# A hybrid decoder block on 8 cores: weights laid out by the host, a front in units of 512 columns, both diagonal masks on VectorE, late loads issued singly

**Profiler page.** One profiled execution on the slowest core, in us unless ns is written; L12 is line 12 of the kernel. 1 busy time (PEld: TensorE's weight loads), 2 busy tenths in 40 slices (PEclk: granted clock), 3 DMA queues, 4 the chain that ended last, 5 costly groups with the idle time before them and its releaser, 6 DMA issues.

```text
span 3256.7 us, 62973 instructions; the slowest of 8 cores (3223.2 to 3256.7 us)
## 1 busy us (share of the span) xinstructions
PE 2842.2 (87%) x23526; PEld 1571.3 (48%) x23526; DVE 1392.8 (43%) x3505; ACT 1620.7 (50%) x2066; POOL 726.1 (22%) x1087
## 2 busy tenths in 40 slices
PE   3998889858796688888989899898699999999998
PEld 1555666636454344444545555554244444444443
DVE  3873444424684846555353533523222221222222
ACT  2558989959464535566767778783011001101100
POOL 2664443121221513223131221210000000000000
PEclk9999999979898798999999999998899999999999
DMA  6325787090223223323131312113754444433432
GB/s 139 134 94 57 71 77 80 12 57 12 63 89 72 70 91 112 125 72 123 59 116 59 116 41 80 74 50 143 193 162 162 150 143 154 167 129 131 162 137 90
DMA packets 190118, 331.15 MB, mean 102 GB/s; under 512 B 103297, under 2 KB 126082, under 8 KB 184578
## 3 DMA queue, kind: packets, MB, share of 16 engines
q1 hardware_dynamic: 80610, 271.19, 24.6%
q0 software_dynamic: 109216, 55.94, 13.8%
HBM read 307.53 MB, written 76.55 MB: 118 GB/s over the span
## 4 chain that ended last, share of the span: by engine, by line
PE 69%; DVE 12%; issue 8%; ACT 6%; DMA 3%; POOL 1%; SPq 1%; DVEq 1%; ACTq 0%; POOLq 0%
PE pair L1680 18%; PE pair L1692 9%; PE pair L1429 7%; PE pair L1386 6%; PE pair L816 4%; ACT arena L585 4%; PE pair L459 4%; PE pair L1414 4%; PE pair L531 3%; PE pair L1439 3%; PE pair L1456 3%; PE pair L493 2%; ACT arena L1488 1%; DVE arena L1546 1%; DVE arena L1523 1%
## 5 line engine op out<-in xcount | busy, mean ns | idle before, releaser
L1488 ACT ACTIVATE arena<-pair 128x1024 bf16<-128x1024 f32 (+2 forms) x744 | 732.9, 1004 | 365.9 <-PE pair L1386 224.1
L1680 PE MATMUL pair<-arena 128*128 128x512 bf16 x2816 | 612.4, 380 | 23.2 <-DMA arena<-wgu_s 23.2
L585 ACT ACTIVATE arena<-pair 128x1024 bf16<-128x1024 f32 (+1 forms) x544 | 491.5, 1074 | 71.8 <-PE pair L493 71.1
L1699 ACT ACTIVATE arena<-pair 128x512 f32<-128x512 f32 x176 | 105.1, 597 | 789.4 <-PE pair L1680 789.4
L1680 PEld LDWEIGHTS pair<-arena 128*128 128x128 bf16 x2816 | 276.1, 98 | 358.1 <-issue 28.5
L1414 PEld LDWEIGHTS pair<-arena 128*128 128x128 bf16 x5808 | 287.7, 101 | 225.9 <-issue 101.3
L1414 PE MATMUL pair<-arena 128*128 128x65 bf16 (+1 forms) x5808 | 320.9, 199 | 61.8 <-DVE arena L1546 45.7
L531 PE MATMUL pair<-arena 128*128 128x129 bf16 x4224 | 301.4, 224 | 70.0 <-POOL arena L370 52.6
L1386 PE MATMUL pair<-arena 128*128 128x512 bf16 (+3 forms) x1152 | 322.5, 367 | 12.5 <-DVE arena L1539 7.6
L1714 DVE TENSOR_TENSOR arena<-arena,pair 128x512 bf16<-128x512 f32 x176 | 121.0, 688 | 489.1 <-ACT arena L1699 489.1
L531 PEld LDWEIGHTS pair<-arena 128*128 128x128 bf16 x4224 | 251.1, 99 | 131.5 <-issue 131.1
(11 more groups left out here) (183 smaller groups left out, 3260.1 us busy)
## 6 DMA issues: line engine op xcount, KB each, us to landing
arena<-wgu_s SPq DMA_DIRECT2D x176, 512.0 KB, 3.6
arena<-wm_s SPq DMA_DIRECT2D x64, 768.0 KB, 4.3
arena<-x SPq DMA_DIRECT2D x64, 512.0 KB, 5.5
arena<-xTn_s SPq DMA_DIRECT2D x16, 1024.0 KB, 7.1
h_s<-arena SPq DMA_DIRECT2D x32, 512.0 KB, 2.6
arena<-h_s SPq DMA_DIRECT2D x32, 512.0 KB, 4.5
y<-arena POOLq DMA_DIRECT2D x32, 512.0 KB, 3.0
xTn_s<-arena SPq DMA_DIRECT2D x8, 1024.0 KB, 4.7
```

What stands on the lines that cost most here:

```text
L585: h.activation(out=pbuf[n % NP].rearrange("p (s q) -> p s q", s=2)[:, :, 0:w], in_=src.rearrange("p (s q) -> p s q", s=2)[:, :, 0:w], func ...
L1488: h.activation(out=dst, in_=src, func=AF.Exp, scale=0.125)._wait_ge(qk_pe, s["e"] + 1).then_inc(ex_a, 1)
L1680: ins = h.matmul(bk(4 + 2 * (j % 2) + i), wr[J % 4][:, i, k, :], hT[G % 2][:, k, :], start=k == 0, stop=k == 7, skip_group_check=True)
```

**Old kernel.**

| what | value |
|---|---|
| time, median of 3 runs | 3248.36 us (3244.94 to 3567.15) |
| profiled execution, its time | 3258.22 us |
| its span, slowest core (all cores) | 3256.7 us (3223.2 to 3256.7) |
| TensorE matmul busy | 2842.2 us (87%) |
| ScalarE busy | 1620.7 us (50%) |
| VectorE busy | 1392.8 us (43%) |
| GpSimd busy | 726.1 us (22%) |
| granted TensorE clock, slowest core | 0.951 |
| DMA packets, all / under 512 B | 190118 / 103297 |
| chain that ended last | PE 69%, DVE 12%, issue 8%, ACT 6%, DMA 3% |

**Reference program.**

```python
# per batch element: SEQ 4096, D_MODEL 1024, HEAD_DIM 64, D_FF 2816
u = rms_norm(x, attn_norm_g)
dq, dk, dv, nq, kc, vc, ks, vs, kw, vw, ngate, mgate = split(u @ w_in)   # 512, 512, 512, 512, 6x128, 24, 2048
dq, dk = apply_rope(dq), apply_rope(dk)                # 4 heads, 2 components of 64 each
# mixer A, differential attention
p = softmax(where(kpos <= qpos, dq @ dk.T * 64**-0.5, -1e30))            # both components
y_a = (p[0] - lam * p[1]) @ dv                         # values 128 wide
y_a = rms_norm(y_a, diff_subln_g) * (1 - lam_init) @ w_branch_a
# mixer B, NSA: keys compressed (two-layer MLP on windows of 32 + cmp_pe), selected, sliding window
y_b = (g0 * o_cmp + g1 * o_sel + g2 * o_win) @ w_branch_b
h = x + (sigmoid(mg0) * y_a + sigmoid(mg1) * y_b) @ w_out
v = rms_norm(h, ffn_norm_g)
h = h + (silu(v @ w_gate) * (v @ w_up)) @ w_down
return rms_norm(h, final_norm_g)
```

**Change tried.** The host puts the weights, the positions and the compression's position embeddings into the order in which they lie on the chip, one contiguous run for each partition, so that the 32 casts for wm_s become 8, and the 44 for wgu_s become 22. On GpSimd the three weight blocks of the front are issued one by one with other work between, and on SyncE the second tile of x goes ahead of the positions. The first eight tiles (four before) run block by block. Rotation, transposition and the copy after it go by units of 512 columns, not by pairs of units. Both components' diagonal masks are on VectorE. The normalisation of a finished query block, which took all its instructions in two slots, is cut into four parts that are put into slots with at most two of them. The weights of NSA and of the compression are loaded in 4 and 11 single issues, one in each fourth slot, as are the casts.

```diff
-    units = [(t, i) for i in range(3) for t in range(4)] + [(t, i) for t in range(4, NT) for i in range(3)]
+    units = [(t, i) for i in range(3) for t in range(8)] + [(t, i) for t in range(8, NT) for i in range(3)]
+    nu = len(units)
     upos = {u: n for n, u in enumerate(units)}
     ropes = [u for u in units if u[1] < 2]
     rpos = {u: n for n, u in enumerate(ropes)}
+    rope_at = {upos[u]: r for u, r in rpos.items()}
     ring = (2, 3, 6, 7)
+    tr_at = {}
+    for t in range(2, NT):
+        n = t - 2 if t < 8 else 12 + t if t < 12 else 3 * (t - 4)
+        tr_at.setdefault(n, []).append(t)
...
-    tok = [cv.t(BF16, 1024) for _ in range(4)]
+    tok = [cv.t(BF16, 512) for _ in range(4)]
...
-    post_at = {}
-    used = -1
-    for k in range(nk):
-        used = max(ev_of[k] + 1, used + 1)
-        post_at[used] = k
-    yan_at = {}
-    used = -1
-    for s, k in sorted(post_at.items()):
-        used = max(s + 2, used + 1)
-        yan_at[used] = k
...
+    part_at = {}
+    part_of = {}
+    todo = []
+    s = 0
+    while len(part_of) < 4 * nk:
+        if s - 1 in ev_at:
+            todo += [(ev_at[s - 1], i) for i in range(4)]
+        n = 0
+        while todo and n < (1 if s in ev_at or s in mask_at else 2):
+            k, i = todo[0]
+            if n and i != 1 and len(todo) < 5:
+                break
+            if i == 3 and part_of[k, 2] > s - 2 and len(todo) < 5:
+                break
+            todo.pop(0)
+            part_at.setdefault(s, []).append((k, i))
+            part_of[k, i] = s
+            n += 1
+        s += 1
...
-        for i, c0 in enumerate((C_DQ, C_DK, C_DV)):
-            h.dma_start(out=W[:, i], in_=c.w_in_d[:, c0:c0 + 512].rearrange("(k p) c -> p k c", p=128)).then_inc(w_ld[i], 16)
         h.memset(dv_all[:, :, :, 128:129], 1.0).then_inc(one_p, 1)
+        h.dma_start(out=W[:, 0], in_=c.wdq_d[0]).then_inc(w_ld[0], 16)
...
-            for r in (2 * s - 2, 2 * s - 1):
-                if r < 0:
+            if n - 1 in rope_at:
+                r = rope_at[n - 1]
+                h.wait_ge(rope_v, 3 * (r + 1))
+                wait_pos(h, qt_pe, r - 3)
+                h.tensor_tensor(out=tok[r % 4], in0=ra[r % 2], in1=rb[r % 2], op=ALU.add).then_inc(add_p, 1)
+        h.wait_ge(tri_ld, 16)
+        qm = qg = qn = qc = 0
+        for n in range(nslots):
+            if n % 4 == 1:
+                h.wait_ge(ex_a, max([e + 1 for e in range(ns) if spos[e] <= n - 1], default=0))
+                if n > spos[2 * nh] + 8 and qn < 4:
+                    if qn == 0:
+                        h.wait_ge(pv_pe, 2 * nh)
+                    nsa_weights(c, h, qn)
+                    qn += 1
+                elif n > spos[3 * nh] + 8 and qc < 11:
+                    if qc == 0:
+                        h.wait_ge(pv_pe, 3 * nh)
+                    cmp_weights(c, h, qc)
+                    qc += 1
+                elif qm < 8:
+                    h.dma_start(out=c.wm_s[qm], in_=c.wmg_d[qm]).then_inc(c.wm_ld, 16)
+                    qm += 1
+                elif qg < 22:
+                    h.dma_start(out=c.wgu_s[qg], in_=c.wgu_d[qg]).then_inc(c.wgu_ld, 16)
+                    qg += 1
+            for k, i in part_at.get(n, []):
+                if i != 2:
                     continue
-                t, i = ropes[r]
-                h.wait_ge(rope_v, 3 * (r + 1))
-                wait_pos(h, qt_pe, t - 3)
-                h.tensor_tensor(out=tok[t % 4][:, 512 * i:512 * i + 512], in0=ra[r % 2], in1=rb[r % 2], op=ALU.add).then_inc(add_p, 1)
-
-        def cast_wm(q):
-            dc, i = divmod(q, 4)
-            if i < 2:
-                src = c.w_in_d[:, C_MG + i * 1024 + dc * 128:C_MG + i * 1024 + (dc + 1) * 128]
-                dst = c.wm_s[dc, :, 8 * i:8 * i + 8]
-            else:
-                src = (c.wa_d, c.wb_d)[i - 2][:, dc * 128:(dc + 1) * 128]
-                dst = c.wm_s[dc, :, 16 + 4 * (i - 2):20 + 4 * (i - 2)]
-            h.dma_start(out=dst, in_=src.rearrange("(k p) c -> p k c", p=128)).then_inc(c.wm_ld, 16)
-
-        def cast_wgu(q):
-            j, i = divmod(q, 2)
-            wsrc = (c.wg_d, c.wu_d)[i]
-            h.dma_start(out=c.wgu_s[j, :, i], in_=wsrc[:, j * 128:(j + 1) * 128].rearrange("(k p) c -> p k c", p=128)).then_inc(c.wgu_ld, 16)
-
-        h.wait_ge(tri_ld, 16)
-        qm = qg = 0
-        for n in range(nslots):
-            if n == spos[2 * nh] + 6:
-                h.wait_ge(pv_pe, 2 * nh)
-                nsa_weights(c, h)
-            if n == spos[3 * nh] + 6:
-                h.wait_ge(pv_pe, 3 * nh)
-                cmp_weights(c, h)
-            if n in mask_at:
-                k = mask_at[n]
-                m = diag_n[k]
-                P = pbuf[m % NP][:, 0:512].rearrange("p (b q) -> p b q", b=4)[:, 0:3:2, :]
-                h.wait_ge(ex_a, m + 1)
-                h.tensor_tensor(out=P, in0=P, in1=c.tri[:, 0:1, :].broadcast_to([128, 2, 128]), op=ALU.mult).then_inc(mask_p, 1)
-            elif n % 6 == 5 and qg < 44:
-                h.wait_ge(ex_a, max(e for e in spos if spos[e] <= n - 1) + 1)
-                cast_wgu(qg)
-                qg += 1
-            elif n % 6 == 2 and qm < 32:
-                cast_wm(qm)
-                qm += 1
-            if n in post_at:
-                k = post_at[n]
                 b = k % 2
                 h.wait_ge(post_v, 8 * (k + 1))
                 h.tensor_scalar(out=sst[b][:, 2:4], in0=sst[b][:, 0:2], scalar1=1.0 / 128, scalar2=EPS, op0=ALU.mult, op1=ALU.add).then_inc(prs_p, 1)
                 h.wait_ge(prs_p, 2 * k + 1)
                 h.tensor_tensor(out=sst[b][:, 4:6], in0=sst[b][:, 2:4], in1=c.mhalf[:, 0:2], op=ALU.pow).then_inc(prs_p, 1)
-        for q in range(qg, 44):
-            cast_wgu(q)
-        for q in range(qm, 32):
-            cast_wm(q)
+        assert (qn, qc, qm, qg) == (4, 11, 8, 22)
...
     def sync(h):
         h.dma_start(out=xt[0], in_=c.x_d[0:128, :]).then_inc(x_ld[0], 16)
         h.dma_start(out=c.gffn_b[:], in_=c.attn_g_d.partition_broadcast(128)).then_inc(gat_ld, 16)
-        h.dma_start(out=pos_i, in_=c.pos_d.rearrange("(t p) o -> p (t o)", p=128)).then_inc(pos_ld, 16)
+        h.dma_start(out=xt[1], in_=c.x_d[128:256, :]).then_inc(x_ld[1], 16)
+        h.dma_start(out=pos_i, in_=c.pos_d).then_inc(pos_ld, 16)
         h.dma_start(out=invf_b, in_=c.invf_d.partition_broadcast(128)).then_inc(pos_ld, 16)
-        for t in range(1, 4):
+        for t in range(2, 4):
             h.dma_start(out=xt[t], in_=c.x_d[t * 128:(t + 1) * 128, :]).then_inc(x_ld[t], 16)
-        h.dma_start(out=lam_sb, in_=c.lam_d).then_inc(lam_ld, 16)
-        h.dma_start(out=c.g08[:], in_=c.subg_d.partition_broadcast(128)).then_inc(cst_ld, 16)
         for tt in range(4, NT + 4):
             if tt < NT:
                 h.wait_ge(xs_v, tt - 3)
                 h.dma_start(out=xt[tt % 4], in_=c.x_d[tt * 128:(tt + 1) * 128, :]).then_inc(x_ld[tt % 4], 16)
+            if tt == 16:
+                h.dma_start(out=lam_sb, in_=c.lam_d).then_inc(lam_ld, 16)
+                h.dma_start(out=c.g08[:], in_=c.subg_d.partition_broadcast(128)).then_inc(cst_ld, 16)
...
-        for t in range(4):
-            xtr(t)
-        for n, (t, i) in enumerate(units):
-            if n % 3 == 0 and 4 + n // 3 < NT:
-                xtr(4 + n // 3)
-            if n % 3 == 1 and n >= 7:
-                qktr(n // 3 - 2)
-            if n % 4 == 0 or n >= 12:
+        xtr(0)
+        xtr(1)
+        for n in range(nu + 5):
+            for t in tr_at.get(n, []):
+                xtr(t)
+            if n - 4 in rope_at:
+                r = rope_at[n - 4]
+                h.wait_ge(add_p, r + 1)
+                wait_pos(h, qc_a, r - 1)
+                for hd in range(4):
+                    ins = h.transpose(bkb(4 + r % 2)[:, hd * 128:(hd + 1) * 128], tok[r % 4][:, 128 * hd:128 * hd + 128], c.ident_bf[:])
+                ins.then_inc(qt_pe, 1)
+            if n >= nu:
+                continue
+            t, i = units[n]
+            if n % 8 == 0 and n < 24:
                 h.wait_ge(w_ld[i], 16)
             h.wait_ge(xgc_a, t + 1)
...
-                    h.wait_ge(mask_p, k + 1)
-                    h.wait_ge(mask_v, k + 1)
+                    h.wait_ge(mask_v, 2 * (k + 1))
...
                 h.wait_ge(xTn_st[g % 2], 16 * (g // 2))
-                h.wait_ge(pj_pe, 12 * (g - 1))
+                h.wait_ge(pj_pe, 20 if t == 8 else 24 if t == 12 else 12 * (g - 1))
...
+        for n in range(-4, nu + 6):
+            for t in tr_at.get(n + 4, []):
+                square(t)
+            if n == -2:
                 xcopy(0)
+            if n == -1:
                 xcopy(1)
                 sines(0)
-            if 3 <= tt <= NT:
-                xcopy(tt - 1)
-            for t in dvc_at.get(tt, []):
+            for t in tr_at.get(n, []):
+                xcopy(t)
+            if 2 <= n < nu + 2 and units[n - 2][1] == 2:
+                t = units[n - 2][0]
```

(227 more changed lines are left out.)

47 lines of the change are left out of this document (11 added, 36 removed).

**Forecast.** It took the start to bound the front, and ScalarE's exponentials, waiting for TensorE and through it GpSimd's masks, to pace differential attention. 40 + 36 + 8 + 2 - 2 = 84 us, so 3248 - 84 = 3164 us, range 3140 to 3192.

**Outcome.** About level: a run takes 0.36% less time than it did.

| | before | after |
|---|---|---|
| time, median of 7 runs each | 3249.67 us | 3239.84 us |
| ratio of the times, with its 95% interval | | 0.9964 (0.9949 to 0.998) |
| span of the profiled slowest core | 3256.7 us | 3235.9 us |
| first exponential, median of 8 cores | 256.4 us | 239.9 us |
| first to last exponential, median of 8 cores | 561.1 us | 543.6 us |

In some executions, of the kernel before and after alike, cores of one die were granted a lower clock and took longer (3270.58 to 3567.15 us in these two sets); the medians include them, while ratios, ranges and single times leave them out.

A forecast was written before the change was run, and what follows sets the result against it.

The forecast's parts named there:

- 40 - 2: Front: 40 us saved by reordered position and x loads, less 2 us for twice as many, smaller ScalarE copies.
- 36 + 8: Differential attention: 36 us from removing the 680 to 700 us stall and some slow clock, 8 us from masks on VectorE.
- The later loads' longer packets: Waits of 23.2 us for wgu_s and 15.6 us for nq_s are touched by longer packets; 2 us saved.
- Front, 40 us saved by positions as plain rows and x's second tile first, projections near 18 us: Kernel start: projections begin near 18 us instead of 56.6; loads and VectorE give some back, about 40 us saved.
- The stall at 680 to 700 us and its slow clock, 36 us: TensorE, empty behind GpSimd's embedding loads, then at clock 0.61: contiguous small loads issued singly save 36 us.
- Both masks on VectorE, 8 us: Differential attention: eleven other mask waits hold TensorE 18.6 us; VectorE takes both halves, exponentials stay, 8 us saved.
- VectorE's masks queueing, or the wide passes starving, as the way to a slower kernel: Front saves nothing, masks queue at 64 diagonals for 83 us, giving 3295 us; slower by over 2%: chance 0.02.
- Smaller ScalarE copies, 2 us lost: Front: twice as many, smaller ScalarE copies cost 2 us.

**Why the prediction was wrong.**

The forecast was 3164 us; 3239.84 was measured. On the median core the front won 16.5 us where 40 - 2 were forecast, differential attention 17.5 where 36 + 8 were, and the stretch from NSA attention to the FFN lost 26.2 where 2 were to be won; the FFN won 4.9. **The main cause: the change made a burst of the casts of later weights.** Before, one slot in six carried half a block of wgu_s and another one of the four parts of a block of wm_s; after it each fourth slot of differential attention carries a whole block until all 30 are out. From 240 to 400 us GpSimd's queue moved 16.98 MB, 9.07 before, the DMA engines were full, and stores of 64 KB landed after 58.3 us, 3.7 before. Issuing the same casts in each twelfth slot, and nothing else, brought the span from first to last exponential from 543.6 to 501.5 us and the kernel to 3191.7 us. The prediction never costed this spacing, though the diff shows it.

How the burst costs time is shown in part: the double-buffered output was not free, so VectorE stood once for 11.4 us and TensorE for 11.8 (9.0 to 16.1 us of VectorE on the eight cores). A larger part, 18.0 to 30.7 us of TensorE a core from 240 to 400 us against 0 to 3.1 with the casts spread, has no releaser in the profile and stays open.

**The second cause: long packets at the FFN's start.** The later loads' longer packets were booked as 2 us won. They lost 26: w_down in runs of 44 KB let the first gate and up block, issued at the same moment from SyncE's queue, land so late that TensorE waited 49.3 us and not 23.2. With w_down by rows (4 KB runs) alone the wait was 23.4 us and the kernel took 3213.8 us; GpSimd's queue then moved 5.28 MB around this point in 2594 packets, where it had moved 5.77 MB in 288. The Trainium skill, "DMA: Bandwidth & Descriptors", section "Queues, rings and completion order", says that each DMA engine takes turns between the queues that have work for it and changes only after a whole packet. That a queue of larger packets so gets the larger share is drawn from it here; the two waits, 49.3 and 23.4 us, agree. The FFN itself gained 4.9 us (918.7 to 913.8), as w_down was there sooner; with w_down by rows it took 919.6 us.

Point by point:

- *Front, 40 us saved by positions as plain rows and x's second tile first, projections near 18 us.* The mechanism was right: 20.57 us of issue became 0.68. The size was wrong: 16.5 us. Projections began at 32.0 us on the median core, not near 18. On the slowest core the second tile was squared at 17.27 us; with the front's weights loaded in 2 KB runs, at 11.38. The third came at 27.65, and two steps stood behind it: ScalarE's copy of tile 0, placed behind the squares of tiles 2 to 4, at 31.37, and VectorE's scaling of tile 2, placed behind the angles of the positions, at 31.58. TensorE's program has the transposes of tile 2 ahead of the first projection; they began at 33.11, released by VectorE there and on two more cores and by the copy on the other five, and the projection at 33.91. The 2 KB runs alone brought projections 6 us and the first exponential 3.7 us forward; no other order was tried. Also, 56.6 us was the slowest core's start; the median core had begun at 51.7, so 5 us of the 40 were never there.
- *The stall at 680 to 700 us and its slow clock, 36 us.* The mechanism was right: TensorE is busy 18.55 of those 20 us, where it had been 0. ScalarE is busy 37.9 of the 40 us from 680 to 720, where it had been 7.4, so the size is near too, though no run has this part of the change alone.
- *Both masks on VectorE, 8 us.* Right in kind and near in size: with the casts in each twelfth slot, one mask back on GpSimd made differential attention 6.5 us longer (508.0 for 501.5) and the kernel 8 to 14 us slower. GpSimd's masks held TensorE for only 7.7 us in that run, not for the 18.6 of the kernel before, so what the move is worth beside the old casts isn't measured. In the changed kernel TensorE waited 4.3 us for VectorE's masks, 5.7 before, when VectorE did half of them.
- *VectorE's masks queueing, or the wide passes starving, as the way to a slower kernel.* Neither decided it: the wait for the masks was 4.3 us in all, and the front came out 16.5 us shorter.
- *Smaller ScalarE copies, 2 us lost.* Not separated.

Undoing these causes comes near the forecast: with w_down and the front's weights by rows and the casts in each twelfth slot, the kernel took 3167.01 us, 3 us from the forecast, partly by luck: differential attention came out better than forecast (561.1 to 500.4 us, where 36 + 8 were booked) and the front worse (256.4 to 234.8, where 40 - 2 were). That the sum then fits doesn't make its terms right.

**What to carry to other kernels.**

When background transfers are merged into fewer, larger ones, hold the bytes per unit of time, and choose the slots between issues from that: before and after, compare bytes issued per slot, and look at how long the smallest foreground transfer takes to land. Long contiguous runs made a background load quicker here (36.6 us for 58.5) and the transfers beside it slower, so give them to what is needed first. Read a start-up term on the median core, and check what stands ahead of each step in its engine's own program.

**What had not been expected.**

- With the casts still in each fourth slot, reading them in runs of 512 B was worse than in long ones (3265.35 us against 3239.84): stores landed after 9.2 us, but GpSimd itself was held up to 25.4 us at a time in front of a cast.
- In the congested stretch of the changed kernel TensorE also idled with no releaser in the profile ("issue"): on the slowest core 14.0 us in 5 pieces of up to 4.9 us before matmuls of the scores and 8.9 us in 4 before those of the values; with the casts in each twelfth slot the pieces there were 1.4 us at most. The profile lists an instruction queue among the DMA queues (199 packets, 3.26 MB over the span), so late instruction loads could explain it, but no run isolated that.
- Differential attention went below what stall and masks account for: 561.1 - 501.5 = 59.6 us, where the stall's 36 and the masks' 6.5 make 42.5. The remaining 17 us may be the traffic of the old casts (DMA share 0.6 to 1.0 there) or the normalisation cut into parts; which is open. The 36 is itself a forecast, and the 6.5 was measured beside sparser casts.
